# gMLP stage of a hybrid encoder on eight cores: constants spread before the transposes, first splits interleaved, gelu before the later split, row sums one chunk earlier

**Trace summary.** One profiled execution on the slowest core, in us unless ns is written; L12 is line 12 of the kernel. 1 busy time (PEld: TensorE's weight loads), 2 busy tenths in 40 slices (PEclk: granted clock), 3 DMA queues, 4 the chain that ended last, 5 costly groups with the idle time before them and its releaser, 6 DMA issues.

```text
span 862.3 us, 8317 instructions; the slowest of 8 cores (852.4 to 862.3 us)
## 1 busy us (share of the span) xinstructions
PE 556.2 (65%) x2846; PEld 220.8 (26%) x2855; DVE 492.3 (57%) x1107; ACT 220.7 (26%) x463; POOL 429.7 (50%) x447
## 2 busy tenths in 40 slices
PE   4999999955774344443343388878675555656556
PEld 1456975432321010100000033312442100101101
DVE  4865999476687676867774510200358456564440
ACT  4654974232211201120220042220331110212100
POOL 6207700075686555655665655553017755635552
PEclk9899999888686555555555579997996655555657
DMA  9999889999999999999999999997999999999996
GB/s 275 332 332 323 271 289 325 331 318 292 333 330 320 322 331 319 327 322 322 326 330 330 326 322 325 305 305 231 300 330 317 330 320 323 329 318 327 321 301 222
DMA packets 62229, 270.64 MB, mean 314 GB/s; under 512 B 7364, under 2 KB 7748, under 8 KB 58348
## 3 DMA queue, kind: packets, MB, share of 16 engines
q0 software_dynamic: 55824, 202.76, 72.7%
q1 hardware_dynamic: 6364, 67.36, 24.0%
HBM read 269.83 MB, written 0.26 MB: 313 GB/s over the span
## 4 chain that ended last, share of the span: by engine, by line
DMA 58%; PE 16%; DVE 8%; POOL 7%; issue 7%; ACT 2%; SPq 0%; POOLq 0%; DVEq 0%; ACTq 0%
DMA arena<-in_u_table,arena 38%; DMA raw<-in_v_table,arena 11%; DMA arena<-in_v_table,arena 6%; PE mid L1213 3%; POOL arena L486 3%; DVE arena L1028 3%; PE acc L1438 3%; DMA wide<-in_rows 2%; DMA raw<-in_stream 2%; POOL arena L498 2%; PE pair L1227 2%; PE bank L1245 2%; POOL raw L498 2%; DVE wsp L762 2%; PE acc L1280 1%
## 5 line engine op out<-in xcount | busy, mean ns | idle before, releaser
L486 POOL DMA_INDIRECT arena<-in_u_table,arena x192 | 187.8, 978 | 267.5 <-DVE arena L972 118.4
L1438 PE MATMUL acc<-raw,arena 128*64 128x512 f32 x424 | 161.6, 859 | 122.0 <-DMA raw<-in_v_table,arena 112.8
L1028 DVE SCALAR_TENSOR_TENSOR arena<-arena,mid 128x1024 f32<-128x1024 f32 x128 | 156.1, 1219 | 122.9 <-DMA arena<-in_u_table,arena 122.2
L1438 PE MATMUL acc<-arena 128*64 128x512 f32 x344 | 137.7, 889 | 109.8 <-DMA arena<-in_v_table,arena 107.4
L498 POOL DMA_INDIRECT raw<-in_v_table,arena x106 | 102.5, 967 | 64.1 <-issue 22.0
L695 ACT ACTIVATE arena<-arena 128x4 f32<-128x4 f32 x48 | 9.9, 205 | 401.1 <-DVE arena L1028 401.1
L498 POOL DMA_INDIRECT arena<-in_v_table,arena x86 | 82.4, 958 | 43.1 <-issue 19.4
L762 DVE TENSOR_TENSOR wsp<-raw,wsp 128x2048 bf16<-128x2048 f32 x36 | 85.1, 2398 | 20.7 <-ACT wsp L529 20.6
L1438 PEld LDWEIGHTS acc<-raw,arena 128*64 128x64 f32 x424 | 32.9, 175 | 243.3 <-issue 198.2
L1028 DVE SCALAR_TENSOR_TENSOR arena<-arena,pair 128x1024 f32<-128x1024 f32 x48 | 58.5, 1219 | 36.8 <-DMA arena<-in_u_table,arena 36.1
L1438 PEld LDWEIGHTS acc<-arena 128*64 128x64 f32 x344 | 26.5, 179 | 206.4 <-issue 191.6
(11 more groups left out here) (273 smaller groups left out, 618.0 us busy)
## 6 DMA issues: line engine op xcount, KB each, us to landing
raw<-in_stream SPq DMA_DIRECT2D x25, 2048.0 KB, 17.2
wsp<-in_stream SPq DMA_DIRECT2D x5, 2048.0 KB, 21.1
arena<-in_u_table,arena POOLq DMA_INDIRECT x192, 17.5
raw<-in_stream SPq DMA_DIRECT2D x4, 512.0 KB, 11.1
raw<-in_v_table,arena POOLq DMA_INDIRECT x106, 17.0
arena<-in_v_table,arena POOLq DMA_INDIRECT x86, 16.0
xres<-in_x_main SPq DMA_DIRECT2D x1, 512.0 KB, 5.6
arena<-in_mix_main POOLq DMA_DIRECT2D x1, 512.0 KB, 13.9
```

Of the source, the lines that this page charges most:

```text
L486: pool.indirect_dma_start(u_rows[g % U_RING], None, u_tables[layer], bass.IndirectOffsetOnAxis(ap=expert[:, r, k:k + 1], axis=0)) \
L1028: nc.vector.scalar_tensor_tensor(u_rows[g % U_RING], u_rows[g % U_RING], 1.0, x_, ALU.mult, ALU.mult, accum_out=dots[:, r, k:k + 1]).then_ ...
L1438: mm = nc.tensor.matmul(acc_[OWN * half:OWN * half + OWN, :], diag[v % DIAGS], v_row(layer, v)[:, 512 * half:512 * half + 512], start=laye ...
```

**Timings so far.**

| | us |
|---|---|
| median of 3 runs | 864.22 (863.32 to 879.76) |
| the profiled execution | 864.03 |
| its span on the slowest core, core 6 | 862.3 |
| spans of the eight cores | 852.4 to 862.3 |
| PE busy | 556.2 (65%) |
| DVE busy | 492.3 (57%) |
| ACT busy | 220.7 (26%) |
| POOL busy | 429.7 (50%) |
| bytes moved by DMA | 270.64 MB, mean 314 GB/s |

**Task.**

```python
def rmsnorm(x, g):
    y = x * lax.rsqrt(jnp.mean(x * x, axis=-1, keepdims=True) + EPS)
    return y * g

def chunk_gmlp(h, w_in, b_in, ln_g, ln_b, w_s, b_s, w_out, b_out):   # h 512 x 1024, w_in 1024 x 6144
    z = jax.nn.gelu(h @ w_in + b_in)
    u, v = z[..., :3072], z[..., 3072:]
    v = layernorm(v, ln_g, ln_b)
    v = v.reshape(B, S // 128, 128, 8, 384)
    w = w_s * mask[None]                                             # 8 groups, 128 x 128 positions
    v = jnp.einsum('gij,bnjgc->bnigc', w, v) + b_s.T[None, None, :, :, None]
    y = u * v.reshape(B, S, 3072)
    return y @ w_out + b_out

def reference(...):                                                  # DEPTH = 2
    for i in range(DEPTH):
        h = rmsnorm(x, mix_norm_g[i])
        x = x + (chunk_gmlp(h, ...) if i == 0 else window_sink_attention(h, ...))
        h = rmsnorm(x, ffn_norm_g[i])
        x = x + peer_layer(h, ...)   # 8 heads, top 16 of 16384 experts each: rows of two tables gathered
    return x
```

**Modification.**

- The loads of `spread_row` and `bias_row` are issued before the stream of chunks, not behind chunk 1.
- The spread of `spread_row` runs on PE ahead of the transposes, into the banks `pb[6]` and `pb[7]` in place of the accumulators; ACT copies from there.
- The spread of `bias_row` stands between the fourth and fifth matmul of chunk 0's first pass, not ahead of its low pass.
- ACT casts quarter 0 ahead of the first half of `hT`, quarter 1 and 2 behind the first and the second half, then quarter 3. DVE subtracts half a chunk behind each half of `hT`, not all of it behind the norm.
- In a value chunk, ACT applies gelu before it casts the chunk three ahead.
- POOL issues the loads of the mixing matrices when chunk 2 is there, not chunk 4; row sums and their copies come at value chunk 3 in place of 4. The row sums wait for `x_biased`, since they write the accumulators.

```diff
--- before.py
+++ after.py
@@ -336,6 +336,8 @@
                         .then_inc(sem("mask_loaded"), 16)
             sp.dma_start(xres[:, :], x_main).then_inc(sem("x_loaded"), 16)
             sp.dma_start(xe, x_prev).then_inc(sem("xe_loaded"), 16)
+            sp.dma_start(spread_row[:, :], b_s).then_inc(sem("bs_loaded"), 16)
+            sp.dma_start(bias_row[:, :], rows[0:1, :]).then_inc(sem("rows_loaded"), 16)
             for c in range(NSPLIT):
                 if c >= RAW:
                     sp.wait_ge(lo_done, 2 * (c - RAW + 1))
@@ -347,9 +349,6 @@
                         sp.dma_start(raw[0][:, at], stream[0, :, at]).then_inc(loaded, 16)
                 else:
                     sp.dma_start(raw[c % RAW][:, :], stream[c]).then_inc(raw_loaded[c % RAW], 16)
-                if c == 1:
-                    sp.dma_start(bias_row[:, :], rows[0:1, :]).then_inc(sem("rows_loaded"), 16)
-                    sp.dma_start(spread_row[:, :], b_s).then_inc(sem("bs_loaded"), 16)
             for i in range(RAW + WSP):
                 dst, loaded, _n = direct_place(i)
                 if i < RAW:
@@ -429,7 +428,7 @@
             nc.gpsimd.iota(iota16[:, :], [[1, TOPK]], base=0, channel_multiplier=0,
                            allow_small_or_imprecise_dtypes=True).then_inc(sem("iota_ready"), 1)
             bias_pieces()
-            pool.wait_ge(raw_loaded[0], 32)
+            pool.wait_ge(raw_loaded[2], 16)
             pool.dma_start(wm, mix_main).then_inc(sem("mix_loaded"), 16)
             pool.dma_start(wp, mix_prev).then_inc(sem("mix_loaded"), 16)
             pool.dma_start(keysT[:, :, :, :], keys).then_inc(sem("keys_loaded"), 16)
@@ -544,19 +543,19 @@
                     link(nc.scalar.activation(junk[0:rows_, :], src, ACT.Square, accum_out=ss[0:rows_, col:col + 1]))
                     nc.scalar.activation(root[0:rows_, col:col + 1], ss[0:rows_, col:col + 1], ACT.Sqrt, scale=1.0 / D,
                                          bias=epsilon[0:rows_, 0:1]).then_inc(sem("root_ready"), 1)
+                first_quarter(0)
                 for half in range(2):
                     act.wait_ge(sem("hTf_ready"), half + 1)
                     nc.scalar.copy(hT[0][:, 4 * half:4 * half + 4, :], hTf[:, 4 * half:4 * half + 4, :]) \
                         .then_inc(sem("hT_hi"), 1)
-                    first_quarter(2 * half)
-                    first_quarter(2 * half + 1)
+                    first_quarter(1 + half)
+                first_quarter(3)
                 act.wait_ge(sem("hTf_ready"), 3)
                 nc.scalar.copy(heT[0], heTf).then_inc(sem("hT_hi"), 1)
 
             def gmlp():
 
                 for c in range(NV):
-                    split_hi(c + WSP)
                     act.wait_ge(sem("v_mm"), c + 1)
                     if c == 3:
                         act.wait_ge(sem("bias_split"), 7)
@@ -565,13 +564,14 @@
                     act.wait_ge(split_used, c + 1)
                     nc.scalar.activation(ve[:, c, :], pb[4 + c % 2][:, 0:256], ACT.Gelu_apprx_tanh) \
                         .then_inc(sem("v_gelu"), 1)
+                    split_hi(c + WSP)
                     if c == 0:
 
                         for half in range(2):
                             act.wait_ge(sem("row_spread"), half + 1)
-                            nc.scalar.copy(bs_b[:, 4 * half:4 * half + 4, :].rearrange("p g i -> p (g i)"), accs[half]) \
+                            nc.scalar.copy(bs_b[:, 4 * half:4 * half + 4, :].rearrange("p g i -> p (g i)"), pb[6 + half][:, :]) \
                                 .then_inc(sem("bs_ready"), 1)
-                    if c == NV - 2:
+                    if c == NV - 3:
 
                         act.wait_ge(sem("rowsum_mm"), 1)
                         for half in range(2):
@@ -785,6 +785,7 @@
                     dve.wait_ge(sem("hT_hi"), half + 1)
                     nc.vector.tensor_tensor(hT[1][:, at, :], hTf[:, at, :], hT[0][:, at, :], ALU.subtract) \
                         .then_inc(sem("hT_lo"), 1)
+                    split_lo(0, (half,))
                 dve.wait_ge(sem("hT_hi"), 3)
                 nc.vector.tensor_tensor(heT[1], heTf, heT[0], ALU.subtract).then_inc(sem("hT_lo"), 1)
 
@@ -1138,7 +1139,6 @@
 
             nc.vector.memset(epsilon[:, :], EPS).then_inc(sem("epsilon_ready"), 1)
             first_norm()
-            split_lo(0)
             split_lo(1)
             add_acc("out_bias", "x_biased")
             gmlp()
@@ -1161,6 +1161,8 @@
             HIGH, LOW = ((0, 0), (1, 0)), ((0, 1),)
 
             def first_norm():
+                pe.wait_ge(sem("ones_ready"), 1)
+                spread("bs_loaded", [pb[6][:, :], pb[7][:, :]])
                 pe.wait_ge(sem("ident_ready"), 1)
                 pe.wait_ge(sem("xn_ready"), 1)
                 for half in range(2):
@@ -1185,6 +1187,7 @@
 
                 pe.wait_ge(sem("mix_folded"), 2)
                 pe.wait_ge(sem("bs_ready"), 2)
+                pe.wait_ge(sem("x_biased"), 2)
                 for half in range(2):
                     at = slice(4 * half, 4 * half + 4)
                     last = nc.tensor.matmul(accs[half], ones[:, :], rowsum[:, at, :].rearrange("p g i -> p (g i)"),
@@ -1197,9 +1200,9 @@
                     pe.wait_ge(sem("v_gelu"), 2 * (c - 1))
                 w = [p_.rearrange("p (k n) -> p k n", n=512) for p_ in parts(C_V + c)]
                 for i, (a_, b) in enumerate(HIGH + LOW):
-                    if c == 0 and b:
-                        out_bias()
                     for k in range(KT):
+                        if c == 0 and i == 0 and k == 4:
+                            out_bias()
                         if c == 0 and i == 0 and k % 2 == 0:
                             pe.wait_ge(hi_done, k // 2 + 1)
                         if k % 4 == 0:
@@ -1288,10 +1291,7 @@
             def gmlp():
                 for c in range(NV):
                     v_chunk(c)
-                    if c == 0:
-                        pe.wait_ge(sem("x_biased"), 2)
-                        spread("bs_loaded", accs)
-                    if c == NV - 2:
+                    if c == NV - 3:
                         mix_sums()
                 for c in range(NU):
                     if c == NU - 1:
@@ -1561,7 +1561,6 @@
                 nc.tensor.matmul(pb[5][:, 0:1], twin[:, :], ss[:, 5:6], start=True, stop=True).then_inc(sem("ss_twin"), 1)
 
             first_norm()
-            pe.wait_ge(sem("ones_ready"), 1)
             gmlp()
             x0_transposed()
             queries(0)
```

**After the run.** Run time went down by 0.68%.

The kernel after takes 859.05 us (median of 8 runs, 856.2 to 861.58), the kernel before 864.47 us in the same comparison. The ratio is 0.9932 with a 95% interval of 0.9915 to 0.9949, that is 5.9 us less (4.4 to 7.3); the two medians as listed are 5.4 us apart. The profiled execution took 856.81 us; its span is 855.1 us on the slowest core, core 5.

The account below looks back on a forecast made before the run. Transfers were taken to set the time nearly everywhere, with 6.0 us of idle queues at 80 to 120 us. Chunk 1's gain of 3 to 5 us was taken as 3.7 off 864.2: 860.5 us, 8 in 10 between 856.5 and 864.2.

Parts of the forecast that it names:

- The value stage hands on what chunk 1 gains: Value stage from 35.17 us: runs without a gap worth naming, so chunk 1's gain reaches its end.
- Gelu ahead of the cast and earlier mixing loads: Value stage: both move work that nothing waited for, so no gain and no loss.
- The sum for chunk 1, 3 to 5 us: First 35 us on PE: 1.98 + 1.45 to 3.67 - 0.6, some 3 to 5 us gained.
- 1.98 us in full: After chunk 0 on PE: moving the position-bias spread ahead of the transposes removes all its 1.98 us.
- the wait for the bias row, 1.06 us: Within chunk 0: PE's 1.06 us wait, with the 2.61 us spread, makes up to 3.67 us removable.
- The two loads ahead of the stream, put at 0.6 us: Before the chunk stream: two more small loads cost about 0.6 us.
- the limit of 1.45 us: Within chunk 0: bias column ready on POOL at 27.40 us, matmul at 28.85; only 1.45 us counts unless POOL moves.
- Nearly everywhere the transfers set the time, but 6 us of idle queues take the gain up: DMA at 80 to 120 us: 6.0 us of idle queues wait for buffers; buffers free 4 us earlier fill 4.
- The way to the other side: First chunks to chunk 3: mixing loads and constants delay chunks, PE waits, 1 to 2 us more lost, 866 us.

**Why the prediction was right in its number and wrong in a step.**

The forecast was 860.5 us with 856.5 to 864.2 as its range; 859.05 us was measured. The main cause of the gain: value chunk 1 begins 5.7 us sooner (28.6 against 34.3 us, medians of the eight cores), two waits that would have eaten this further on, for gelu and for the folded mixing matrices, are moved out of the way by the other half of the change, and DMA queues that had idled in the u and output stages are filled. With the early half alone (constants, spreads and quarters), chunk 1 began just as early, at 28.6 us, but the gMLP ended at 157.8 against 158.0 us, and the time was that of the kernel before (ratio 0.9988, 0.9957 to 1.0019). With the late half alone (gelu ahead of the cast, earlier mixing loads, row sums one chunk earlier) the ratio was 0.9992 (0.9968 to 1.0017). Both together give 0.9932. Neither half is worth 5.9 us and the two don't add up. Of the late half, gelu ahead of the cast is what the early half needs first: with it added the ratio was 0.9962 (0.9943 to 0.9982).

- *The value stage hands on what chunk 1 gains.* Wrong as it was put, "from then on the value stage runs without a gap worth naming". It ran without a gap, but not with 5 us of room. In the kernel before, gelu of chunk 0 was done at 41.80 us and PE took chunk 2 at 43.74 us, 1.94 us later on the slowest core and 0.5 to 6.4 us later over the eight. ACT works its list in order, and gelu stood behind the cast of chunk 3, which waits for a transfer that doesn't come sooner however early PE is. With the early half alone gelu was done at 40.7 to 42.1 us, no sooner than before (40.0 to 41.8 us), and PE, there 5 us early, waited 3.4 to 5.8 us for it.
- *Gelu ahead of the cast and earlier mixing loads: "no gain, no loss", since nothing waited for them.* This is the step that failed. That the number came out even so is luck: the change held both halves, while by the forecast's reasoning the early half alone would have gained as much, and it gained nothing that can be measured. With the early half and gelu first, but mixing loads and row sums as before, the wait went over to the folded matrices (1.5 to 6.8 us on the eight cores), and the gMLP ended at 156.6 us, 1.4 of the 6.0 us sooner. With gelu behind the cast and the mixing loads early, PE still waited for gelu, 2.7 to 5.5 us on three of the four cores that can be read. Only both give the end at 152 us. The times are less sharp: early half and gelu first gave a ratio of 0.9962 (0.9943 to 0.9982), 3.3 us less, more than its 1.4 us at the gMLP end, and with the mixing loads early as well 0.9952 (0.9932 to 0.9973). That the earlier mixing loads gain something on top is thus shown by the milestones of the traces and not by the times. And already the kernel before had one such wait, PE standing 1.28 us at the row sums until POOL had folded the matrices (70.57 us on core 6), which the forecast passed over.
- *Row sums at chunk 3.* Left out of the sum, and rightly: with this alone put back to chunk 4 the ratio was 0.9952 (0.9932 to 0.9973), no different within its interval. At chunk 3 PE even waits up to 2.4 us for the matrices on two cores.
- *The sum for chunk 1, 3 to 5 us.* The total was near, 5.3 us on the slowest cores and 5.7 us in the medians, but its terms were mis-sized in ways that cancel in part, and that is luck. "1.98 us in full" for the spread behind the chunk: its time doesn't vanish. Ahead of the transposes it takes 3.75 us, and the transposes start 1.9 us later in the medians (10.3 against 8.4 us). That start counts, as PE then has no pause until chunk 1 on the slowest core. Within the chunk the forecast took the wait for the bias row, 1.06 us, and its spread, 2.61 us, as what could go. The spread stays and takes 3.77 us. But all pauses of PE between the first transpose and chunk 1 are gone, 26.06 - 21.65 = 4.4 us on the slowest core, where the forecast counted 1.06 us of them; most of the rest were waits for cast quarters. The two loads ahead of the stream, put at 0.6 us, delayed the issue of its first load by 0.8 to 0.9 us; chunk 1 came 0.4 us later (cast from 22.1 against 21.7 us, medians) and chunk 2 no later (28.5 against 28.6 us). The column that picks the bias, taken as ready at 27.40 us or a little sooner, was ready at 22.81 + 0.81 = 23.62 us, so the limit of 1.45 us hardly acted: PE waited for that column 0.5 and 1.0 us on two cores and not at all on six. It is no fixed time, though: in the kernel before four cores waited 0.8 to 4.4 us for it, and in the run with the row sums put back PE waited 4.5 and 4.6 us for it on two cores, which began chunk 1 at 34.6 and 35.2 us. How the gain at chunk 1 divides among the constants, the quarters and the halves of DVE was not measured one by one.
- *Nearly everywhere the transfers set the time, but 6 us of idle queues take the gain up.* Right, and more of it than the 4 us that the forecast let be filled. At 80 to 140 us the DMA share rose from 0.871 to 0.964 in the mean of the eight cores, (0.964 - 0.871) x 60 = 5.6 us, beside 5.9 us in the time. The opposite test agrees: with chunk 1 held back by 9.3 us, by 48 matmuls more ahead of it, the share fell to 0.844, 7.2 us of new idle, and the time rose by 8.9 us against the kernel after, good to about 3 us. After the first gather nothing changed: the mean share between 200 and 840 us is 0.98 before and after.
- *The way to the other side*, full queues that delay the first chunks and make PE wait for the row sums, did in part occur (the matrices land at 50.44 us, some 20 us after POOL begins to wait for them, and two cores wait 1.3 and 2.4 us), but without cost that the time shows.

That an in-order engine holds back work behind a wait is also what the Trainium skill says, on the page Perfetto Trace Analysis, in the section on the per-engine timelines: ACT, DVE and GpSimd are "strict FIFO". The traces agree: with the early half alone PE was through with chunk 0 before it began chunk 1 at 26.77 us on one core, ACT stood idle for 2.52 us before the cast of chunk 3, and gelu ran only behind that cast, at 40.32 us.

**What to carry to other kernels.**

Before you count an earlier start as handed on, read for each engine behind it how long its result lay ready before it was used (here 1.94 us on the slowest core, 0.5 to 6.4 us over all): a wait of zero does not say how much room there is, and of a gain no more than the smallest of these rooms gets past that point. On an in-order engine, put the short operation that frees a buffer ahead of the long one that waits for a transfer. And judge such edits together: two halves, neither of which gained anything that could be measured alone, made 0.7% when both were in.

**What the runs showed of the hardware.**

- A pause costs more than its length. With the early half alone PE stood 5.84 us and then needed 7.54 us for 24 matmuls that take 5.35 us otherwise; the granted clock was 1.00 at 30 to 35 us, already 0.50, the level of 1.2 GHz, in the last 2.25 us of the pause and on to 44 us, and 1.00 again from 48.8 us. The windows of that kernel, core 5, some of which overlap:

```profile
30.00:35.00 5.00, 5.00 (x59) 3.42 (x57) 4.29 (x3) 2.79 (x2) 0.00 (x0) 1.00 1.00 331
35.00:41.00 6.00, 0.41 (x6) 0.10 (x2) 4.35 (x3) 5.66 (x5) 0.00 (x0) 0.82 1.00 358
39.00:41.25 2.25, 0.00 (x1) 0.01 (x1) 2.25 (x2) 2.22 (x5) 0.00 (x0) 0.50 1.05 357
41.00:44.00 3.00, 2.75 (x7) 1.04 (x8) 1.68 (x4) 3.00 (x5) 2.14 (x4) 0.50 0.97 317
44.00:50.00 6.00, 6.00 (x37) 2.84 (x37) 5.41 (x4) 2.52 (x3) 0.11 (x1) 0.86 1.00 310
48.80:52.00 3.20, 3.20 (x51) 2.66 (x52) 0.61 (x2) 0.00 (x0) 0.00 (x0) 1.00 0.98 334
```

  The Trainium skill, TensorE: Matmul & The Clock Gate, part 1, says of the array that it runs at 1.2 GHz by default and "activity releases the throttle". This trace agrees: 0.50 in the pause, 1.00 when PE has worked again.
- The granted clock is no full guide to the first microseconds. After the change the four matmuls of the first spread took 3.75 us and those behind chunk 0 of the kernel before 1.98 us, at a granted clock shown as 1.00 in both stretches. From 19.65 to 24.70 us, too, the clock is shown as 1.00 while the weight loads of the matmuls of 512 columns begin 0.43 us apart (20.05, 20.48, 20.91 us), twice the 0.22 us of one such matmul in chunk 2 (24 in 5.35 us).
- A short POOL operation can take many times as long beside DVE. The sum of two 18x6 tiles took 2.12 us in the kernel before at 22.33 us, while DVE ran its long subtractions of two SBUF tiles without a pause (19.50 to 29.56 us), and 0.52 us after the change at 22.23 us, when DVE had no long one to run before 24.05 us. So it is not less work that made the bias column ready 3.8 us sooner. The sum of the same size just ahead of it shows it on every core: over the eight profiled kernels it took 2.23 or 2.24 us wherever a long subtraction of DVE ran beside it and 0.19 or 0.20 us wherever none did. The fold of the mixing matrices took 4.26 or 4.27 us on all eight cores with the early half alone, where it began beside such a subtraction, and 2.3 us with gelu first as well. Spans on POOL are rough in the profile. The Trainium skill, GPSIMD Engine Reference, key points, names this sharing of SBUF interfaces with "DVE instructions in a 2-port perf mode or with two SBUF inputs"; the trace agrees.
